# Modulation of a two-layer transformer block: plain f32 products in four column groups in place of three split products

**Profiler page.** The page is one execution under the profiler, slowest core; times in us unless marked ns, Lnnn a source line. Parts: engine busy times, 40 slices in busy tenths (PEclk is TensorE's granted clock), DMA queues, the critical chain, the costliest instruction groups (busy, mean ns, idle before and its releaser), DMA issues. The chain is left out here.

```text
span 3360.4 us, 58401 instructions
## 1 busy us (share of the span) xinstructions
PE 2794.8 (83%) x23412; PEld 2247.4 (67%) x23412; DVE 2079.2 (62%) x2419; ACT 1434.7 (43%) x1547; POOL 526.2 (16%) x406
## 2 busy tenths in 40 slices
PE   5799899588866799999926899985886669999994
PEld 3599776388755577777614898773885557777773
DVE  4633554644353789989836433556454459998985
ACT  4311443222221577777625112442221337777773
POOL 0202000133212111211010210002222211121101
PEclk9899897698876899999968898996898769999997
DMA  9320000000124699999757210000002359999994
GB/s 332 126 72 20 23 0 0 4 1 0 69 83 194 249 379 382 383 383 385 282 213 254 88 44 23 1 1 4 1 0 69 139 221 372 385 381 383 387 380 140
DMA packets 132276, 575.58 MB, mean 171 GB/s; under 512 B 12396, under 2 KB 35692, under 8 KB 82668
## 3 DMA queue, kind: packets, MB, share of 16 engines
q1 hardware_dynamic: 124968, 548.46, 42.7%
q0 software_dynamic: 7168, 25.17, 3.2%
HBM read 537.84 MB, written 38.90 MB: 172 GB/s over the span
## 5 line engine op out<-in xcount | busy, mean ns | idle before, releaser
L1934 ACT ACTIVATE ff_w_hi<-ff_w_raw 128x2048 fp32r<-128x2048 f32 x376 | 720.0, 1917 | 309.9 <-PE ex_gp L1858 128.2
L1981 DVE TENSOR_TENSOR ff_w_lo<-ff_w_raw,ff_w_hi 128x2048 fp32r<-128x2048 f32 x376 | 835.4, 2282 | 13.9 <-ACT ff_w_hi L1934 13.9
L2003 POOL DMA_INDIRECT summed<-ex_ye,ex_sent x32 | 90.2, 2819 | 920.1 <-issue 683.8
L1852 PE MATMUL ex_up<-ff_w_hi,ex_xe_hi 128*96 128x512 f32 x512 | 203.1, 397 | 5.9 <-ACT ff_w_hi L1934 5.9
L186 PE MATMUL mod_ps<-mod_w_hi,silu_hi 128*2 128x256 f32 x384 | 111.2, 290 | 115.9 <-DVE mod_w_lo L197 114.9
L1852 PE MATMUL ex_gp<-ff_w_hi,ex_xe_hi 128*96 128x512 f32 x512 | 204.0, 398 | 3.3 <-DVE ex_xe_lo L2036 3.3
L1852 PE MATMUL ex_yp<-ff_w_hi,ex_hidT_hi 128*96 128x512 f32 x512 | 202.4, 395 | 3.7 <-DVE ex_hidT_lo L2036 3.7
L1853 PE MATMUL ex_yp<-ff_w_hi,ex_hidT_lo 128*96 128x512 f32 x512 | 202.6, 396 | 0.0
L1853 PE MATMUL ex_gp<-ff_w_hi,ex_xe_lo 128*96 128x512 f32 x512 | 202.4, 395 | 0.0
L1853 PE MATMUL ex_up<-ff_w_hi,ex_xe_lo 128*96 128x512 f32 x512 | 201.9, 394 | 0.0
L590 PE MATMUL pj_ps<-pj_w_hi,pj_hT_hi 128*128 128x256 f32 (+1 forms) x576 | 164.2, 285 | 3.4 <-DVE pj_w_lo L516 3.4
(11 more groups left out here) (317 smaller groups left out, 7062.8 us busy)
## 6 DMA issues: line engine op xcount, KB each, us to landing
ff_w_raw<-w_e_gate SPq DMA_DIRECT2D x128, 1024.0 KB, 6.8
ff_w_raw<-w_e_up SPq DMA_DIRECT2D x128, 1024.0 KB, 9.9
ff_w_raw<-w_e_down SPq DMA_DIRECT2D x128, 1024.0 KB, 8.5
fm<-w_mod SPq DMA_DIRECT2D x16, 2048.0 KB, 8.2
pj_w<-w_in SPq DMA_DIRECT2D x20, 1024.0 KB, 5.4
qkv<-w_mod SPq DMA_DIRECT2D x8, 2048.0 KB, 10.6
mo_w<-w_out SPq DMA_DIRECT2D x2, 4096.0 KB, 17.5
stream<-ff_h SPq DMA_DIRECT2D x16, 512.0 KB, 2.6
```

The source lines that it names most:

```text
L1852: pe.matmul(out[:, half, :], hi(2 * q + i), w_hi[:, i, cols], start=(q == 0 and i == 0), stop=False)
L1934: act.activation(f.w_hi[:, n % HI_SLOTS, :, :], f.w_raw[:, n % RAW_SLOTS, :, :], ACT.Copy).then_inc(s.hi, 1)
L1981: eng.tensor_tensor(f.w_lo[:, n % HI_SLOTS, :, :], f.w_raw[:, n % RAW_SLOTS, :, :], f.w_hi[:, n % HI_SLOTS, :, :].bitcast(F32), ALU.subtra ...
L2003: pool.indirect_dma_start(g.summed[:, :], bass.IndirectOffsetOnAxis(sent[:, u:u + 1], 0), ye[:, u, :], None, compute_op=ALU.add).then_inc( ...
```

**Old kernel.**

| | before |
|---|---|
| device time, median of 3 | 3364.59 us (3364.52 to 3364.95) |
| profiled execution: its time, its span | 3362.08 us, 3360.4 us |
| busy share of the span: PE, DVE, ACT, POOL | 83%, 62%, 43%, 16% |
| mean granted TensorE clock | 0.884 of full speed |
| DMA, mean over the span | 171 GB/s |

**Task.**

```python
s_l, s_c = jax.nn.silu(c), jax.nn.silu(c_ctx)
for i in range(DEPTH):                                  # DEPTH = 2
    m_l = jnp.split((s_l @ w_mod[i] + b_mod[i])[:, None, :], 6, axis=-1)
    m_c = jnp.split(s_c @ w_mod[i] + b_mod[i], 6, axis=-1)
    h = jnp.concatenate([modulate(rms_norm(x_c, g_pre_mix[i]), m_c[0], m_c[1]),
                         modulate(rms_norm(x_l, g_pre_mix[i]), m_l[0], m_l[1])], axis=1)
    proj = h @ w_in[i]
...
```

**Change tried.** The weights are no longer split. Each chunk of 512 columns is multiplied as plain f32: eight products with a stationary operand of 32 columns (the two conditions and 30 columns of zeros). Block k writes to the PSUM partitions from 32 (k mod 4), so the eight products lie in four column groups of the array, two added up in each. ScalarE copies the four partial rows of 128 partitions out of PSUM, and one more product with a constant 128 x 2 selection matrix adds the four and brings the two rows to partitions 0 and 1, where VectorE adds the bias for 512 columns at a time. There are six chunk buffers instead of three, three of them in memory of their own. The loop over chunks is unrolled on all engines; the loads of `x` follow chunk 6. Semaphores have fixed numbers from 112 on, and the modulation with the projection, and the attention, each have a set of semaphores of their own, which a barrier with a clear ends. The SiLU writes into the padded operand.

```diff
--- before.py
+++ after.py
@@ -52,10 +52,12 @@
 NCC = CTX // CH
 KAPPA = -float(np.exp(-0.5))
 NEG = -1e30
+FIRST_SEM = 112
 
 
 O_ID, O_TRI, O_LM, O_HB, O_HS, O_IOTA, O_I64 = 0, 128, 384, 768, 896, 898, 962
-N_CST = 1026
+O_SEL = 1026
+N_CST = 1028
 TRI_LT, TRI_LE, TRI_GT, TRI_GE = range(4)
 
 C_W0, C_A0, C_KK, C_KA, C_RK, N_COL = 0, 4, 8, 10, 12, 14
@@ -108,21 +110,22 @@
 
 
 
-    NCHUNK, SLOTS, W, HW, SPLITS = 6 * D // 512, 3, 512, 256, 3
+    NCHUNK, SLOTS, W = 6 * D // 512, 6, 512
     with ExitStack() as stack:
         a = Scope(nc, stack)
 
         fm, qkv = (v.rearrange("p a b -> p (a b)") for v in (g.fm[:, :, :], g.qkv[:, :, :]))
+        own = a.sb("mod_w", [P, SLOTS - 3, KD, W])
         wm = [v.rearrange("p (k n) -> p k n", k=KD) for v in (fm[:, 0:KD * W], fm[:, KD * W:2 * KD * W], qkv[:, 0:KD * W])]
-        w_hi, w_lo = (a.sb("mod_w" + n, [P, SPLITS, KD, HW], F32R) for n in ("_hi", "_lo"))
+        wm += [own[:, n, :, :] for n in range(SLOTS - 3)]
+        part = a.sb("mod_part", [P, 2, W])
         rows = a.sb("mod_rows_sb", [2, 6, D])
         gains = a.sb("mod_gains", [2, 4, D])
         rowsf = rows[:, :, :].rearrange("s a b -> s (a b)")
-        ps = a.ps("mod_ps", [2, 2, 512])
+        ps, sps = a.ps("mod_ps", [P, 2, W]), a.ps("mod_sps", [2, 2, W])
         w_loaded = [g.sem(f"mod_w_loaded{s}") for s in range(SLOTS)]
-        w_high, w_low = g.sem("mod_w_high"), g.sem("mod_w_low")
         rows_loaded = g.sem("mod_rows_loaded")
-        prod = g.sem("mod_product")
+        prod, kept, joined = g.sem("mod_product"), g.sem("mod_kept"), g.sem("mod_joined")
         biased = g.sem("mod_biased")
         folded = g.sem("mod_folded")
         stored = g.sem("mod_stored")
@@ -138,16 +141,15 @@
                 sync.dma_start(rowsf, at(g.b_mod, layer).partition_broadcast(2)).then_inc(rows_loaded, 16)
                 sync.dma_start(gains[:, :, :].rearrange("s a b -> s (a b)"),
                                at(g.gains, layer).partition_broadcast(2)).then_inc(rows_loaded, 16)
-                load(1, 1)
-                load(2, 2)
-                sync.wait_ge(g.stream_copied, 32)
-                for t in range(NT):
-                    sync.dma_start(j.x[:, t, :], g.stream[t * P:(t + 1) * P, :]).then_inc(j.x_loaded[t], 16)
-                with sync.Fori(1, NCHUNK // SLOTS) as i:
-                    for s in range(SLOTS):
-
-                        sync.wait_ge(w_low, (i - 1) * 2 * SLOTS + 2 * s + 2)
-                        load(i * SLOTS + s, s)
+                for s in range(1, SLOTS):
+                    load(s, s)
+                for s in range(SLOTS):
+                    sync.wait_ge(prod, 2 + s + 1)
+                    load(SLOTS + s, s)
+                    if s == 0:
+                        sync.wait_ge(g.stream_copied, 32)
+                        for t in range(NT):
+                            sync.dma_start(j.x[:, t, :], g.stream[t * P:(t + 1) * P, :]).then_inc(j.x_loaded[t], 16)
                 for c in range(PJ_RAW):
                     load_w_in(sync, g, j, layer, c)
                 sync.wait_ge(folded, 4)
@@ -156,65 +158,52 @@
 
             @block.scalar
             def _(act):
-                def body(i, last):
-                    for s in range(SLOTS):
-                        act.wait_ge(w_loaded[s], i * 16 + 16)
-                        for half in range(2):
-
-                            n = 2 * s + half
-                            act.wait_ge(prod, i * 2 * SLOTS + n + 1)
-                            act.activation(w_hi[:, n % SPLITS, :, :], wm[s][:, :, half * HW:half * HW + HW], ACT.Copy).then_inc(w_high, 1)
-                            if last:
-                                j.norm.square(act, n, lambda e, t: e.wait_ge(j.x_loaded[t], 16))
-
-                assert 2 * SLOTS == NT
-                with act.Fori(0, NCHUNK // SLOTS - 1) as i:
-                    body(i, False)
-                body(NCHUNK // SLOTS - 1, True)
+                for c in range(NCHUNK):
+                    act.wait_ge(prod, 2 + c + 1)
+                    if c >= 2:
+                        act.wait_ge(joined, c - 1)
+                    act.activation(part[:, c % 2, :], ps[:, c % 2, :], ACT.Copy).then_inc(kept, 1)
+                    if c >= NCHUNK - NT:
+                        j.norm.square(act, c - (NCHUNK - NT), lambda e, t: e.wait_ge(j.x_loaded[t], 16))
                 j.norm.sqrt(act)
 
             @block.tensor
             def _(pe):
-                pe.sem_inc(prod, SPLITS)
-                pe.sem_inc(biased, 2)
-                with pe.Fori(0, NCHUNK // SLOTS) as i:
-                    for n in range(2 * SLOTS):
-                        pe.wait_ge(w_low, i * 2 * SLOTS + n + 1)
-                        pe.wait_ge(biased, i * 2 * SLOTS + n + 1)
-                        for k in range(KD):
-                            for m, (c, wk) in enumerate(((g.silu_hi, w_hi), (g.silu_lo, w_hi), (g.silu_hi, w_lo))):
-                                mm = pe.matmul(ps[:, n % 2, 0:HW], c[:, k, :], wk[:, n % SPLITS, k, :],
-                                               start=(k == 0 and m == 0), stop=(k == KD - 1 and m == 2))
-                        mm.then_inc(prod, 1)
+                pe.sem_inc(prod, 2)
+
+                def join(c):
+
+                    pe.wait_ge(kept, c + 1)
+                    if c >= 2:
+                        pe.wait_ge(biased, c - 1)
+                    pe.matmul(sps[:, c % 2, :], g.cst[:, O_SEL:O_SEL + 2], part[:, c % 2, :], start=True, stop=True).then_inc(joined, 1)
+
+                for c in range(NCHUNK):
+                    s = c % SLOTS
+                    pe.wait_ge(w_loaded[s], 16 * (c // SLOTS + 1))
+                    if c >= 2:
+                        pe.wait_ge(kept, c - 1)
+                    for k in range(KD):
+                        quarter = slice(32 * (k % 4), 32 * (k % 4) + 32)
+                        mm = pe.matmul(ps[quarter, c % 2, :], g.silu[:, k, :], wm[s][:, k, :], start=(k < 4), stop=(k >= 4))
+                    mm.then_inc(prod, 1)
+                    if c:
+                        join(c - 1)
+                join(NCHUNK - 1)
 
             @block.vector
             def _(dve):
                 dve.wait_ge(rows_loaded, 32)
-                with dve.Fori(0, NCHUNK // SLOTS) as i:
-                    def low(n):
-                        s, half = n // 2, n % 2
-                        dve.wait_ge(w_high, i * 2 * SLOTS + n + 1)
-                        dve.tensor_tensor(w_lo[:, n % SPLITS, :, :], wm[s][:, :, half * HW:half * HW + HW],
-                                          w_hi[:, n % SPLITS, :, :].bitcast(F32), ALU.subtract).then_inc(w_low, 1)
-
-                    def bias(n):
-                        dve.wait_ge(prod, i * 2 * SLOTS + n + 1 + SPLITS)
-                        c = i * SLOTS * W + n * HW
-                        dve.tensor_tensor(rowsf[:, ds(c, HW)], ps[:, n % 2, 0:HW], rowsf[:, ds(c, HW)],
-                                          ALU.add).then_inc(biased, 1)
-
-                    low(0)
-                    for n in range(1, 2 * SLOTS):
-                        low(n)
-                        bias(n - 1)
-                    bias(2 * SLOTS - 1)
-                dve.wait_ge(biased, 2 + 2 * NCHUNK)
+                for c in range(NCHUNK):
+                    dve.wait_ge(joined, c + 1)
+                    dve.tensor_tensor(rowsf[:, c * W:c * W + W], sps[:, c % 2, :], rowsf[:, c * W:c * W + W],
+                                      ALU.add).then_inc(biased, 1)
+                dve.wait_ge(biased, NCHUNK)
 
                 for sec, gain, pre in ((1, 0, True), (2, 1, False), (4, 2, True), (5, 3, False)):
                     dve.scalar_tensor_tensor(rows[:, sec, :], rows[:, sec, :], 1.0 if pre else 0.0, gains[:, gain, :],
                                              ALU.add, ALU.mult).then_inc(folded, 1)
                 j.norm.roots(dve)
-
 
 
 
@@ -2194,24 +2183,22 @@
 
 
     def __init__(self, nc, stack):
-        self.nc, self.stack, self.nums = nc, stack, []
+        self.nc, self.stack, self.next_sem = nc, stack, FIRST_SEM
 
     def sem(self, name):
-        s = self.stack.enter_context(self.nc.semaphore(name))
-        self.nums.append(s.num)
+        s = self.stack.enter_context(self.nc.semaphore(name, num=self.next_sem))
+        self.next_sem += 1
         return s
 
     @contextmanager
     def semaphores(self):
 
-        outer, nums = self.stack, self.nums
+        outer, first = self.stack, self.next_sem
         with ExitStack() as stack:
-            self.stack, self.nums = stack, []
+            self.stack = stack
             yield
-            first, last = min(self.nums), max(self.nums)
-            assert last - first + 1 == len(self.nums)
-            self.nc.all_engine_barrier(sems_to_clear=range(first, last + 1))
-        self.stack, self.nums = outer, nums
+            self.nc.all_engine_barrier(sems_to_clear=range(first, self.next_sem))
```

(15 more changed lines are left out.)

**Effect.** New time over old: 1.007, so slower.

| | before | after |
|---|---|---|
| device time, median | 3364.95 us (3361.09 to 3368.20, 7 runs) | 3388.85 us (3379.08 to 3396.75, 7 runs) |
| ratio after/before | | 1.007, 95% interval 1.0054 to 1.0085 |
| profiled execution: its time, its span | 3362.08 us, 3360.4 us | 3387.93 us, 3386.2 us |
| mean granted TensorE clock | 0.884 | 0.866 |
| instruction packets on queue 8 | 98 | 171 |

A forecast was written before the change was run, and what follows sets the result against it. The prediction took transfers to bound the modulation once the splits were dropped. Its terms, -19 and -22 us for the two layers' modulations and +8 us for barriers, gave -33 us: 3332 us, range 3316 to 3350.

The forecast's parts named there:

- Transfers bound the new modulation, 28.3 MB in 73.5 us, and the second layer's stage is 19 us shorter: Second layer's modulation: without splits, transfers at 385 GB/s set the time; last bias sum moves from 1836 to about 1817 us.
- The first layer's modulation ends 22 us earlier: First layer's modulation, same loop behind a ScalarE split: last bias sum near 90 us instead of near 112.
- Four column groups work at once: TensorE in the modulation: eight products of a chunk, four at a time, take 1.7 us, 2.6 with the join, 5.2 at lower clock.
- The strongest case for a slower kernel: Modulation: column groups do not overlap, 7.7 us a chunk, 92 us for twelve; 3374 us with barriers; slower given 0.08.
- Two more barriers in each layer, 2 us each: Barriers with semaphore clears added in each layer: an estimated 2 us each, 8 us in all, against the savings.

**Why the prediction was wrong.**

The forecast was 3332 us, from 19 and 22 us saved in the two modulations (one a layer) less 8 us for four added barriers. Measured were 3388.85 us, 24 us slower than before instead of 33 faster.

**The main cause.** The change puts 144 more instructions ahead of the RWKV loop in TensorE's stream. The loop has about 1700 instructions, and code is fetched in blocks of 256 (packets of 16.4 KB at 64 bytes an instruction). It moved from seven blocks into eight. From then on each of its four jumps back per layer waited about 4.9 us for code, queue 8 fetched 171 instruction packets instead of 98, and TensorE went on at the lower clock (0.50 granted in the 6.2 us behind such a wait). The loop lost 27.9 us in the first layer and about 31.8 us in the second. It is shown from both sides: the old kernel with its TensorE stream moved on by 144 instructions and nothing else changed took 3430.75 us, 64 more than unmoved, of which 10 go with the added instructions themselves; the new kernel moved on by another 112, so that the loop lies in seven blocks again, took 3336.73 us with 100 packets, 30 us less than the old kernel. The old kernel moved on by 256, one whole block, kept its loop at 220.4 us in the first layer (220.6 unmoved). Loops that fetched nothing anew took between 220.4 and 226.9 us there, with a granted clock of 0.91 to 0.87, so up to 6 of the 27.9 us may be this spread.

The Trainium skill, "Runtime: NRT & Kernel Launch", section "Instruction fetch mechanics", states that TensorE has room for 2048 instructions, refilled in blocks of 256, and that a taken branch whose target is not in the current window of two pages stalls until the target page is fetched. The packets of 16.4 KB agree with the blocks, and the waits of 4.9 us with the stall. The window of two pages does not agree: the loop in seven blocks jumped back without a fetch (in the old kernel queue 8 moved no packet from 708 to 864 us, a stretch that holds all four jumps of the first layer), and the measurement decides. Why a loop in eight blocks is not kept, when 2048 instructions are eight blocks, was not isolated.

**Transfers bound the new modulation, 28.3 MB in 73.5 us, and the second layer's stage is 19 us shorter: right, a little large.** It took 81.6 us instead of 99.2, 17.6 less, with the transfers at 369 and then 386 GB/s.

**The first layer's modulation ends 22 us earlier: right in kind, a little large.** The first fold of the gains, which ends the stage, moved from 113.2 to 94.9 us, 18.3 us.

**Four column groups work at once: right.** Eight plain f32 products of 512 columns took 1.92 us at full clock and 3.64 us at the lower one, where 1.7 us and the double had been estimated. One after the other they would have taken an estimated 8 x 0.85 = 6.8 us. The strongest case for a slower kernel, 3374 us because the groups do not overlap, had the wrong reason though the kernel did become slower. The Trainium skill, "TensorE: Matmul & The Clock Gate", section "Part 3: Packing small matmuls — row/col tiling", has a measured speedup of 2.38 for three column tiles; here four come to about 6.8 / 1.92 = 3.5, an estimate in which the 6.8 is scaled from products of 384 columns.

**Two more barriers in each layer, 2 us each: wrong in size.** The 2 us were an estimate that no row of the trace showed. From the first fold to the first product of the attention it was 236.8 us and is 237.7; from there to the RWKV preparation 266.0 and 265.6. The barriers cost within 1 us a layer.

**The step that failed** is a term put at nothing without a reason: the sum took every stage that the diff does not touch as unchanged. It counted what the unrolling takes away, the turns of the old loops, and not where it moves the code behind it. The terms that the prediction did have came to -36 us, near its -33 and its range; the RWKV loop's 27.9 + 31.8 = +60 us was in no term, and turned a gain of 36 us into a loss of 24.

**What to carry to other kernels.**

Where a loop on TensorE is long (the other engines were not measured), find how many blocks of 256 instructions it touches, and look again after every change of the code ahead of it, however far away. The signs in a profile are more instruction packets, waits for "issue" at the first instruction of a turn, and a stage slower that the change does not touch. A change should then be judged with the loop moved back into its old place, since 112 idle instructions turned this one from 0.7% slower into 0.9% faster.

**What the runs showed of the hardware that was not expected.**

- A jump back in TensorE's loop of about 1700 instructions waited for no code when the loop touched seven blocks of 256, and about 4.9 us when it touched eight, with nine packets of 16.4 KB for each jump (48 packets instead of 12 in the first layer's loop, four jumps). Of the 28 us lost in the first layer only a part is the idle time: the waits for issue rose from 1.4 to 22.4 us while 6.0 us of the waits for ScalarE at the same place went, which makes 15. The other 13 are longer busy time of TensorE (191.5 us and then 204.6), which goes with the lower clock behind the waits (0.86 granted in the loop instead of 0.91).
- The edge is not sharp. With the old kernel moved on by 48 instructions, so that its loop reached some 20 instructions into an eighth block, two of the four jumps in each layer waited, 134 packets were fetched, and the times ran from 3378 to 3415 us. Moved on by 20, just short of the edge, it took 3367.61 us with 98 packets.
- Waits on a semaphore that has its value are not free in number. With 142 instructions of them at the start of TensorE's stream the first load of a weight was issued at 20.72 us, with 254 at 33.05 us: 0.11 us for each. The end of the first modulation moved by less, 21.4 us with 254 of them (113.2 to 134.6 us) where the load moved by 27.1 (from 5.92 us); what made up the rest was not isolated.
